# The second adaLN gate as two rows spread by TensorE, the expert rows fetched in the experts' stage, and two experts multiplied in halves

**Profile.** How to read it: one execution, slowest core, us unless ns; L and a number is a source line. 1 busy time by engine, 2 the same in 40 slices (tenths; PEclk the granted TensorE clock), 3 DMA queues, 4 the chain that set the end, 5 groups by cost and what they waited for, 6 DMA issues and landing times. The chain is left out here.

```text
span 1654.0 us, 17631 instructions
## 1 busy us (share of the span) xinstructions
PE 1378.5 (83%) x7152; PEld 617.1 (37%) x7152; DVE 506.3 (31%) x1015; ACT 258.1 (16%) x620; POOL 326.1 (20%) x353
## 2 busy tenths in 40 slices
PE   3999778879888899888847988897988889979982
PEld 3544567354232233222313445445322323323220
DVE  1135326234222222222223365423322212312213
ACT  1110322121000000000002315412100001100001
POOL 2020630101131213131000265500111011111100
PEclk8999999879999999999978999997999999989986
DMA  9722989637999999999978230053999999999993
GB/s 340 293 93 96 334 304 403 233 152 294 425 424 424 425 422 411 420 420 422 418 266 275 91 116 14 1 183 146 364 425 425 425 426 416 413 425 424 423 394 146
DMA packets 103355, 519.11 MB, mean 314 GB/s; under 512 B 26229, under 2 KB 31253, under 8 KB 78569
## 3 DMA queue, kind: packets, MB, share of 16 engines
q1 hardware_dynamic: 83256, 491.51, 73.5%
q0 software_dynamic: 11680, 13.24, 2.4%
q10 hardware_dynamic: 8336, 13.22, 2.2%
HBM read 515.96 MB, written 22.89 MB: 326 GB/s over the span
## 5 line engine op out<-in xcount | busy, mean ns | idle before, releaser
L2384 PE MATMUL ps<-ring,e_xT 128*64 128x512 f32 x1920 | 501.6, 666 | 107.1 <-DMA ring<-in_moe_w_up 105.8
L2384 PEld LDWEIGHTS ps<-ring,e_xT 128*64 128x64 f32 x1920 | 146.5, 145 | 405.6 <-issue 396.5
L2399 PE MATMUL ps<-ring,e_hidT 128*64 128x512 f32 x992 | 226.4, 598 | 0.9 <-ACT e_hidT L2547 0.9
L2441 POOL DMA_INDIRECT expert_rows<-e_y,plan_table x64 | 64.9, 1015 | 745.2 <-DVE e_y L2582 745.2
L2591 DVE TENSOR_SCALAR e_sig<-e_sig 128x256 f32<-128x256 f32 x64 | 19.4, 303 | 628.2 <-ACT e_sig L2552 628.2
L1038 PE MATMUL ps<-ring,hT 128*128 128x512 f32 (+1 forms) x288 | 117.7, 570 | 3.4 <-ACT hT L274 1.9
L2547 ACT COPY e_hidT<-ps 128x256 f32<-128x256 f32 x64 | 23.8, 372 | 601.2 <-PE ps L2391 601.2
L2593 DVE RECIPROCAL e_sig<-e_sig 128x256 f32<-128x256 f32 x64 | 112.2, 1753 | 2.2
L2399 PEld LDWEIGHTS ps<-ring,e_hidT 128*64 128x64 f32 x992 | 65.8, 136 | 115.9 <-issue 107.5
L2141 PE MATMUL ps<-ring,mixT 128*128 128x512 f32 x192 | 86.5, 610 | 1.7 <-PEq L1551 0.9
L1038 PE MATMUL ps<-ring,odd_hT 128*128 128x512 f32 (+1 forms) x192 | 82.6, 590 | 4.7 <-DVE odd_hT L278 4.7
(11 more groups left out here) (347 smaller groups left out, 1258.6 us busy)
## 6 DMA issues: line engine op xcount, KB each, us to landing
ring<-in_moe_w_gate SPq DMA_DIRECT2D x62, 2048.0 KB, 16.6
ring<-in_moe_w_up SPq DMA_DIRECT2D x62, 2048.0 KB, 20.9
ring<-in_moe_w_down SPq DMA_DIRECT2D x62, 2048.0 KB, 22.2
ring<-in_ada_w SPq DMA_DIRECT2D x24, 2048.0 KB, 13.5
ring<-in_even_w_in SPq DMA_DIRECT2D x5, 2048.0 KB, 19.2
ring<-in_odd_w_in SPq DMA_DIRECT2D x3, 2048.0 KB, 20.5
ring<-in_even_w_out SPq DMA_DIRECT2D x2, 2048.0 KB, 20.3
own_w<-in_moe_w_gate SPq DMA_DIRECT2D x2, 2048.0 KB, 8.5
```

Of the source, the lines that this page charges most:

```text
L2384: ins = nc.tensor.matmul(T.ps[f * BLK:(f + 1) * BLK, bank, :].rearrange("p (s q k) -> p s q k", s=2, k=2), mine, weights[:, :, c, :].rearr ...
L2399: ins = nc.tensor.matmul(T.ps[n * BLK:(n + 1) * BLK, bank, :], mine, weights[:, j, n * HALF:(n + 1) * HALF], start=(j == 0), stop=(j == FC ...
L2441: nc.gpsimd.indirect_dma_start(out=T.y_dram, out_offset=plan.targets(done), in_=y[:, done % 2, :], in_offset=None, bounds_check=4 * TOK - ...
```

**Old kernel.**

| what | before |
|---|---|
| median of 3 runs (range) | 1654.1 us (1648.0 to 1654.24) |
| profiled execution: its time, its span | 1655.84 us, 1654.0 us |
| mean granted TensorE clock | 0.919 |
| TensorE matmul busy | 1378.5 us (83%) |
| VectorE, ScalarE, GpSimd busy | 506.3, 258.1, 326.1 us |
| bytes moved | 519.11 MB, mean 314 GB/s |
| TensorE idle in the gate and up products (L2384), put down to DMA | 105.8 us |

**Reference program.**

```python
D_MODEL, N_EXPERTS, TOP_K, EXPERT_FF = 1024, 32, 2, 512
def adaln(cvec, w, b):
    return jnp.split(jax.nn.silu(cvec) @ w + b, 6, axis=-1)
...
def run(args):                       # one expert on its tokens
    xb, e = args
    return (jax.nn.silu(xb @ w_gate[e]) * (xb @ w_up[e])) @ w_down[e]
...
# each layer: x = x + gate2 * sum of the two experts' rows, weighted
nq = rmsnorm(nq.reshape(B, T, NAT_HEADS, HEAD_DIM), P['nat_q_g'][j])
nk = rmsnorm(nk.reshape(B, T, NAT_HEADS, HEAD_DIM), P['nat_k_g'][j])   # "the keys"
```

**Patch.**

- A 5,120-element stretch of each partition ("handed") and the mixers' buffer ("mix") are now allocated for the whole kernel; many stages' own buffers become views of them.
- The two fetches of expert rows (6 DMAs each) are issued by ScalarE at the end of the experts' stage, after its stores have landed, and no longer at the start of the next stage.
- The second gate is fetched as two rows in one partition, behind tile 0's rows, and spread by four matmuls with a row of ones into four PSUM banks, from which VectorE reads it.
- In layer 1's projection norm(0) stands before tile 1's sum.
- The neighbourhood attention's keys are scaled by VectorE before its last copy of the projection, no longer by GpSimd; their sums of squares stand before the rotation of the latent attention's keys.
- Expert 1 is multiplied as expert 0 was: first with all of its gate unit, then with all of its up unit, each then freed for the ring. The transposes of expert 0's hidden rows stand between the two.
- Expert 16's down weights lie in the handed room. In layer 0's router stage the wait for the stored raw modulation rows is VectorE's, and no longer ScalarE's.

```diff
@@ -176,6 +176,7 @@
         sb = self.sb
         self.const = sb(ctx, "const", [P, N_CONST])
         self.x = sb(ctx, "x", [P, NT, D])
+        self.mix, self.handed = sb(ctx, "mix", [P, KC, TOK]), sb(ctx, "handed", [P, (NT + 2) * D])
         self.cond = None
         self.ring = sb(ctx, "ring", [P, RING, UNIT])
         self.ps = ctx.enter_context(nc.psum_tensor("ps", [P, 8, 512], F32))
...
@@ -756,10 +764,16 @@
         elif n == 2:
             dve.wait_ge(self.tile_rstd.sem, self.tile_rstd.at(4))
             self.scale(dve, v, self.k_heads, self.stat["k"], odd.g_heads[:, 1, :], self.scaled)
+            self.sum(dve, 10, 13)
             self.rotate(dve, self.k_heads[:, 2:4, :, MLA_NOPE:], self.straight_k(), 1)
-            self.sum(dve, 10, 13)
             dve.wait_ge(self.tile_rstd.sem, self.tile_rstd.at(6))
             self.scale(dve, v, self.nq, self.stat["nq"], odd.g_nat[:, 0, :], self.scaled)
+
+    def scale_keys(self, dve):
+
+
+        dve.wait_ge(self.tile_rstd.sem, self.tile_rstd.at(8))
+        self.scale(dve, self.T.nc.vector, self.nk, self.stat["nk"], self.odd.g_nat[:, 1, :], self.scaled)
     def pool(self, pool):
         T, g, z, odd = self.T, self.T.nc.gpsimd, self.z, self.odd
...
@@ -796,8 +810,6 @@
         turn(self.k_heads[:, 2:4], self.straight_k(), 1)
         pool.wait_ge(self.tile_sums.sem, self.tile_sums.at(13))
         power(self.stat["nk"], HD, self.tile_rstd)
-        pool.wait_ge(self.tile_rstd.sem, self.tile_rstd.now())
-        self.scale(pool, g, self.nk, self.stat["nk"], odd.g_nat[:, 1, :], self.nk_steps)
     def tensor(self, pe, n, t):
         T, nc, odd = self.T, self.T.nc, self.odd
...
@@ -822,6 +834,14 @@
                 ins.then_inc(self.product.sem, self.product.adds(1))
+def handed_rooms(T):
+
+
+    flat = T.handed[:, :]
+    rows = [a.rearrange("p (t d) -> p t d", t=NT) for a in (flat[:, 0:NT * D], T.mix[:, :, :].rearrange("p c t -> p (c t)"))]
+    return rows, flat[0:1, NT * D:].rearrange("p (a d) -> p a d", a=2)
+
+
 class Combine:
...
@@ -830,21 +850,35 @@
         self.gate_in, self.weighted, self.steps, self.added = (
             T.counter(n) for n in ("gate_in", "combine_weighted", "dve_done", "combine_added"))
         self.fetched = [T.counter(f"fetched{t}") for t in range(NT)]
-
-    def load_gate(self, sp):
+        self.spread = T.counter("gate_spread")
+
+    def gate_ps(self, g):
+
+
+        return self.T.ps[:, (2, 6)[g]:(4, 8)[g], :].rearrange("p a n -> p (a n)")
+
+    def tensor(self, pe):
         T = self.T
-        sp.dma_start(self.gate[:, :, :], spread(T.mod_dram[self.l, :, 5 * D:6 * D])).then_inc(
-            self.gate_in.sem, self.gate_in.adds(16))
+        pe.wait_ge(self.gate_in.sem, self.gate_in.at(0))
+        for g in range(2):
+            for n in range(2):
+                ins = T.nc.tensor.matmul(self.gate_ps(g)[:, n * HALF:(n + 1) * HALF], T.c("ones", 1),
+                                         self.gate[:, g, n * HALF:(n + 1) * HALF], start=True, stop=True)
+            ins.then_inc(self.spread.sem, self.spread.adds(1))
     def fetch(self, act):
-        by_tile = self.T.y_dram.rearrange("(a k t p) n -> p k t a n", a=2, k=2, p=P)
+        T = self.T
+        by_tile = T.y_dram.rearrange("(a k t p) n -> p k t a n", a=2, k=2, p=P)
         for t in range(NT):
             for k in range(2):
                 act.dma_start(self.rows[k][:, t, :].rearrange("p (a n) -> p a n", a=2), by_tile[:, k, t, :, :]).then_inc(
                     self.fetched[t].sem, self.fetched[t].adds(16))
+            if t == 0:
+                act.dma_start(self.gate, T.mod_dram[self.l, :, 5 * D:6 * D].unsqueeze(0)).then_inc(
+                    self.gate_in.sem, self.gate_in.adds(16))
     def wait_fetched(self, engine, t):
-        engine.wait_ge(self.fetched[t].sem, self.fetched[t].at(32))
+        engine.wait_ge(self.fetched[t].sem, self.fetched[t].at(0))
     def weigh(self, act, t):
         self.wait_fetched(act, t)
...
@@ -858,9 +892,9 @@
         v.scalar_tensor_tensor(out=a, in0=b, scalar=self.plan.weight[:, 1, t:t + 1], in1=a,
                                op0=ALU.mult, op1=ALU.add).then_inc(self.steps.sem, self.steps.adds(1))
         dve.wait_ge(self.steps.sem, self.steps.now())
-        if t == 0:
-            dve.wait_ge(self.gate_in.sem, self.gate_in.at(16))
-        v.tensor_tensor(a, a, self.gate[:, min(t, 1), :], ALU.mult).then_inc(self.steps.sem, self.steps.adds(1))
+        if t < 2:
+            dve.wait_ge(self.spread.sem, self.spread.at(t + 1))
+        v.tensor_tensor(a, a, self.gate_ps(min(t, 1)), ALU.mult).then_inc(self.steps.sem, self.steps.adds(1))
         dve.wait_ge(self.steps.sem, self.steps.now())
         v.tensor_tensor(x, x, a, ALU.add).then_inc(self.added.sem, self.added.adds(1))
         dve.wait_ge(self.added.sem, self.added.now())
...
@@ -910,6 +944,8 @@
                     continue
                 at = order[n] * 512
                 cols = min(512, total - at)
+                if l and parity and e == n_units * NT - 1:
+                    front.scale_keys(engine)
                 if t < NT - 1:
                     engine.wait_ge(product.sem, product.at(n * (NT - 1) + t + 1))
                 else:
...
@@ -926,7 +962,6 @@
                     sp.dma_start(columns[:, :, g, :],
                                   T.mod_dram[l, g, 0:2 * D].rearrange("(k p c) -> p k c", k=2, c=KC)).then_inc(
                                       loads.sem, loads.adds(16))
-                combine.load_gate(sp)
                 front.load(sp)
                 for t in range(NT):
                     combine.wait_fetched(sp, t)
...
@@ -946,7 +981,6 @@
                                accum_out=stat[:, t:t + 1]).then_inc(squares.sem, squares.adds(1))
             if combine:
-                combine.fetch(act)
                 combine.weigh(act, 0)
                 combine.weigh(act, 1)
                 square(0)
...
@@ -999,8 +1033,8 @@
             if combine:
                 combine.vector(dve, 0)
+                norm(0)
                 combine.vector(dve, 1)
-                norm(0)
                 dve.wait_ge(loads.sem, loads.at(32))
                 modulated.copy_out(dve, turns, hT, modulated.vector, 1, 0, 2)
                 combine.vector(dve, 2)
...
@@ -1056,6 +1090,7 @@
                     modulation.tensor(pe, n)
                 modulation.turn(pe)
             else:
+                combine.tensor(pe)
                 turns.tensor(pe, 0, 2)
             for n in range(n_units):
                 unit(n)
...
@@ -1972,8 +2009,8 @@
                 store_states(T, sp, state_stored)
                 sp.wait_ge(state_stored.sem, state_stored.at(32))
             own_in = T.counter("own_weights_in")
-            for part in range(3):
-                sp.dma_start(own_w[:, part, :].rearrange("p (c n) -> p c n", c=KC if part < 2 else FF // P),
+            for part, room in enumerate((own_w[:, 0, :], own_w[:, 1, :], T.room(0, UNIT))):
+                sp.dma_start(room.rearrange("p (c n) -> p c n", c=KC if part < 2 else FF // P),
                              T.expert_source(l, APART, part)).then_inc(own_in.sem, own_in.adds(16))
             T.load_until(sp, first + 2 + RING)
...
@@ -2060,6 +2095,8 @@
                 dve.wait_ge(powers.sem, powers.at(t + 1))
                 v.tensor_scalar(h[:, t % 2, :], T.x[:, t, :], rstd[:, t:t + 1], None, ALU.mult).then_inc(normed.sem, normed.adds(1))
+            if l == 0:
+                wait_raw_stored(T, dve)
             dve.wait_ge(gate_in.sem, gate_in.at(16))
             update(0)
             norm(0)
...
@@ -2476,14 +2514,15 @@
             over.count(pe)
             for e in range(N_EXP + 1):
                 s = e % 2
-                if e == 0:
-                    pe.wait_ge(turned_out.sem, turned_out.at(1))
-                    for u in (first, first + 1):
-                        pe.wait_ge(T.landing(u), T.landed_at(u))
-                        one_of(pe, T.ring[:, u % RING, :], xT[:, 0, :], 1, T.units[u][3]).then_inc(
-                            T.unit_used.sem, T.unit_used.adds(1))
+                if e < N_EXP:
+                    pe.wait_ge(turned_out.sem, turned_out.at(e + 1))
+                in_turn = e < 2 and e != APART
+                if in_turn:
+                    u = gate_unit(e)
+                    pe.wait_ge(T.landing(u), T.landed_at(u))
+                    one_of(pe, T.ring[:, u % RING, :], xT[:, s, :], 1 + s, T.units[u][3]).then_inc(
+                        T.unit_used.sem, T.unit_used.adds(1))
                 elif e < N_EXP:
-                    pe.wait_ge(turned_out.sem, turned_out.at(e + 1))
                     if e != APART:
                         u = gate_unit(e)
                         slot = u % RING
...
@@ -2491,13 +2530,17 @@
                         pe.wait_ge(T.landing(u), T.landed_at(u))
                         pe.wait_ge(T.landing(u + 1), T.landed_at(u + 1))
                     else:
```

(46 more changed lines are left out.)

34 lines of the change are left out of this document (17 added, 17 removed).

**Predicted.** Nothing runs beside the four changed stretches, so each gain should reach the end; the weights' DMA binds the experts. 6 + 5 + 7 + 4.5 = 22 us gives 1632 us, put at 1633; range 1623 to 1645.

**After the run.** Run time went down by 1.1%.

| what | changed kernel | before, the same runs |
|---|---|---|
| median (range) | 1633.18 us (1630.39 to 1640.37) | 1654.17 us (1648.0 to 1654.79) |
| ratio, 95% interval | 0.9888 (0.9861 to 0.9915) | |
| profiled execution: its time, its span | 1631.54 us, 1629.7 us | 1655.84 us, 1654.0 us |
| mean granted TensorE clock | 0.931 | 0.919 |
| bytes moved | 517.03 MB | 519.11 MB |

A forecast was written before the change was run, and what follows sets the result against it.

The forecast's parts named there:

- Layer boundary: Between layer 0's experts and layer 1's projection: earlier expert-row fetch, gate off the queues, norm(0) before tile 1; 6 us.
- the early fetch: End of the experts' stage: fetch issued by ScalarE right after the last stores starts about 2 us sooner.
- tile 1's sooner landing: Layer boundary: without the 1 MB spread gate beside 3 MB of rows, tile 1 comes about 3 us sooner still.
- the gate's wait of 0.71 us: Layer boundary: the wait for the spread gate's DMA goes, 0.71 us.
- VectorE's half of the modulation: Layer boundary: claimed to still stand behind tile 1 ahead of the first product, though norm(0) no longer does; no separate size.
- Keys: End of layer 1's projection: 3.1 us from the sums' order, VectorE's two scalings 3.7 us instead of 6.3; taken as 5 us.
- Experts in halves: Start of each experts' stage: expert 1's first unit freed near 1168.4, not 1171.9; 3.5 us per layer, 7 in all.
- Last stage: After layer 1's experts: fetch 1.8 us sooner, landing 2.7 us shorter without the gate, spread hidden behind the weighing; 4.5 us.
- The strongest way to the other side: Both boundaries: late gate rows and PSUM copy hold up VectorE, new order idles it; gains eaten, ending near 1657 us.

**Why the prediction was right, and which of its terms were off.**

The kernel went from 1654.2 to 1633.2 us (ratio 0.9888); the forecast was 1633. The main cause is that serial waits became shorter: the fetch of the expert rows behind the end of the experts' stage, the gate's 1 MB beside it, the wait for GpSimd's scaling of the keys, and the dry weights' queue at the start of each experts' stage. With all of them put back, and only the buffers' new places kept, the kernel took 1653.3 us beside a kernel before of 1655.3 (ratio 0.9983). Put back singly beside the same kernel before, one piece for expert 1 gave 1642.1 us, the keys on GpSimd 1643.3, and the late fetches 1645.4, where the changed kernel's ratios make 1636.8 to 1638.1.

- **Layer boundary, forecast 6 us: too large.** From the last store to the first product of the projection the kernel before took 30.4 us, the changed kernel 25.4 and 26.1: 4.3 to 4.9 us. The forecast added 2 us for the early fetch, 3 us for tile 1's sooner landing and the gate's wait of 0.71 us. The fetch gave more, 3.2 us at its issue, and tile 0 landed 1.3 us sooner. The step that failed is tile 1: it was weighed 8.4 us sooner after the last store, and nothing of that arrived. From tile 0's weighing to the first product it is 15.8 us in the changed kernel and 16.2 before. VectorE idled 1.46 us for the spread and, since norm(0) had been moved before tile 1's sum, 2.28 us for the reciprocal root; it took up tile 1 only at 862.00, though that had been weighed by 856.6, and summed it by 865.8. The prediction named VectorE's half of the modulation as what stands behind tile 1. ScalarE's half stands there too, behind its square of tile 1, and was the later one: it released the first product at 868.46. With the fetches late alone the first product came 29.3 us after the store, and with everything undone 29.8, so the early fetch gave nearly all of this gain. The order of norm(0) was never put back alone. An estimate from the rows: tile 1 taken up at 859.05, when VectorE was free, would be summed near 862.8, and in the kernel before the product started 4.4 us after norm(0) did, which makes 867.2 and not 868.46.
- **Keys, forecast 5 us: right in the mechanism, the size uncertain.** GpSimd's last scaling was what the stage ended with; now its end is VectorE's last copy, and TensorE's idle time there is 0.96 us and not 5.78. The first normalisation of the attention came 6.3 us sooner after the queries' power, since the transposes ahead of it no longer ran at half clock (2.80 us at a granted 1.00, not 4.32 at a granted 0.63). The half clock came 7 us long on the attention's first rows instead (granted 0.51 from 984 to 991 us), where two batches of normalisation stood 9.0 us apart and not 7.7. To the end of the attention 5.0 us are left in this pair of profiles. With the keys alone put back it was 8.0 us (24 us at half clock in the stretch), and with everything put back 2.7 (13 us): that 5 was met is in part luck.
- **Experts in halves, forecast 3.5 us in each layer: near it in one, small in the other.** The kernel before had its queue dry for 3.1 us in both layers, and the halves closed the gap. In layer 1, the experts took 466.3 to 466.6 us in four profiles with halves and 468.0 in one, 468.7 to 471.1 in three without, which also had 4 to 17 us more at half clock. In layer 0 the gain shows only partly, 469.3 to 472.2 against 471.6 to 472.6. In the first pair of profiles it is none: there expert 0's 64 products took 10.15 us against 8.90 before, since the clock came back to 2.4 GHz 5.8 us after their start and not 3.1 us. With 44 to 47 us at half clock in the stretch halves took 469.3 to 470.5 us, one piece 471.6 and 471.9; by these few profiles halves give about 2 us in layer 0 at equal clock.
- **Last stage, forecast 4.5 us: right, by errors that cancel.** It measured 4.8 to 4.9 us. The fetch came 3.1 us sooner (1.8 assumed), and tile 0 landed 5.1 us after its issue, not 8.3 (2.7 us less assumed, 3.2 measured). With the fetches late that landing stayed, so it belongs to the gate's bytes. But the spread did not hide behind the weighing: its four products took 7.19 us on a TensorE at half clock, and VectorE waited 1.58 us for the first two.
- **The strongest way to the other side**, VectorE held up by the gate's rows and by the new order, was there in kind: waits of 1.5 us for the spread and 2.3 us for the root. They ate what tile 1 had gained at the boundary, and not the rest.

By these stretches the edits are worth about 4 (boundary), 5 (keys), 3 to 5 (both experts' stages) and 5 us (last stage), 17 to 19 in all; the ratios of the two sets of runs, 0.9888 and 0.9896, make 17 to 18.5, and the version with everything undone lies 15.8 us above the changed kernel. The forecast's sum of 22 us was thus 3 to 6 us too large. The profiled pair's 24.3 us holds 4.7 us from before the first expert product, where of the edits only the buffers' places and one moved wait lie: TensorE's time at 1.2 GHz there was 46 us against 58, and in another profile of the same changed kernel 65 us, with a stretch 6.5 us longer. That the clock alone makes this difference was not isolated. That the median hit the forecast to 0.2 us is luck: in the later runs, beside a kernel before of 1652.4 us, the changed kernel took 1637.9 us, 14.5 us less (ratio 0.9896, 0.9871 to 0.9921).

**What to carry to other kernels.**

Where stages end with a barrier, look for what needs only data that is already there, and issue its DMA before the barrier: it came 3.2 and 3.1 us sooner at the two places. A transfer that is wanted a moment later can delay the one beside it: with the gate's 1 MB issued beside it, tile 0 landed 3.2 us later in the last stage and 1.3 us later at the boundary. Try its place in the queue first: with the same 1 MB issued behind tile 0's rows, tile 0 landed after 5.2 us, as fast as without it, and the rows and matmuls that replaced the 1 MB gained only 0.5 us more in the last stage and 1.1 to 1.8 at the boundary. And when a sum is moved ahead on one engine, follow the in-order program of every other engine to the first consumer; here VectorE took up tile 1 only 5.4 us after it had been weighed, and ScalarE's square of tile 1 stood before the copy that the product waited for.

**What the runs showed of the hardware.**

- Two profiles of one kernel, from two sets of runs, differed by 6.5 us in 370 us without any difference in program, with 46 and 65 us at the half clock. A pair of profiles is not enough for a term of 5 us; a stretch has to be read with its clock.
- Spreading two rows with a contraction of one partition cost as much as a product of 512 columns with all 128: eight records of 0.9 us for four matmuls in 32-bit floats at 1.2 GHz (7.19 us, granted 0.50 in this stretch), beside 0.88 us for each of the projection's first seven records in the second profile of the changed kernel (6.13 us, granted 0.52). The output projection's 16 records of the same width took 7.03 us at 2.4 GHz, 0.44 us each. The Trainium skill, "TensorE: Matmul & The Clock Gate", section "What's actually happening", gives the same two levels, with the lower one after idle time; the trace agrees, TensorE having idled 11.18 us before the spread.
- The gate's DMA slowed the rows of the last stage although SyncE had issued it and ScalarE the rows. The Trainium skill, "DMA: Bandwidth & Descriptors", section "Issuing engines are not separate DMA queues", says that DMAs started by different engines share the same 16 DMA engines; the landing of 8.3 us with the gate's DMA beside it and 5.1 without agrees. Issued by ScalarE behind tile 0's rows, the same 1 MB left tile 0 at 5.2 us and made tile 1 come 1.7 to 2.4 us later.
